# Recurrence of a two-layer decoder: the triangular inverse kept as L x and its transpose, rows and transitions in one product

### What is the reference?

```python
def step(state, inp):
    r_t, w_t, k_t, v_t, kk_t, a_t = inp
    sa = jnp.einsum('bhij,bhj->bhi', state, -kk_t)
    state = (state * w_t[:, :, None, :]
             + sa[..., None] * (kk_t * a_t)[:, :, None, :]
             + v_t[..., :, None] * k_t[..., None, :])
    return state, jnp.einsum('bhij,bhj->bhi', state, r_t)
...
_, y = lax.scan(step, state0, (seq_first(r), seq_first(decay), seq_first(k),
                               seq_first(v), seq_first(kk), seq_first(a)))
```

### Which lines change?

The kernel now carries y, which is L times x, and its transpose, and no x: a level is one product pair, y and its transpose times the block factors that VectorE took from y. The levels are six (the first, of 1, is no longer built beside), and x's transpose is made once at the end by adding the identity on VectorE. The rows `rp` and the transitions `ft` come from one product of double width, for which the turned `bt` is kept beside the scores in `bl`; the identity for `ft` is added by VectorE in place of a product and a ScalarE copy. The first turn takes two whole transposes and four half ones in place of sixteen small products. The order between the levels is adapted in each engine. The diff, cut to its core (the bookkeeping of where each small block lies, the solve and the two last products of `outer` change only in their indices):

```diff
-LEVELS = (2, 4, 8, 16, 32)
+LEVELS = (1, 2, 4, 8, 16, 32)
...
-        bl, kl = sb("bl", [P, 2, NT, 2, C]), sb("kl", [P, 2, NT, 2, C])
-        first = sb("first_factors", [P, 2, 2, NT, C])
-        x0, xt0 = ([first[:, n, h] for h in range(2)] for n in range(2))
-        x, xt = (sb(n, [P, 2, NT, C]) for n in ("x", "xt"))
+        bl, kl = sb("bl", [P, 2, NT, 3, C]), sb("kl", [P, 2, NT, 2, C])
+        yt, xt = (sb(n, [P, 2, NT, C]) for n in ("yt", "xt"))
...
-                        mm(bank[half(b), TB if h == 0 else KB, cols(t)], A[half(h), t, 0, half(b)], bt[half(h), t * P + C * b:t * P + C * b + C],
-                           start=True, stop=True)
-                    for b in range(2):
-                        m = mm(bank[half(1 - b), KB, cols(NT + t)], bt[half(1), t * P + C * b:t * P + C * b + C], A[half(1), t, 0, half(b)],
+                        m = mm(bank[half(b), KB + h, cols(t)], A[half(h), t, 0, half(b)], bt[half(h), t * P + C * b:t * P + C * b + C],
                                start=True, stop=True)
...
-            def product(p, level):
-                if level == 0:
-                    at(pe, p, "xin", 4)
-                else:
-                    at(pe, p, "x", level)
-                for t, h, b in paired:
-                    given = x0[h][half(b), t] if level == 0 else x[half(b), slot(h, t, level - 1), t]
-                    m = mm(bank[side(h, b, t, level), A0 + slot(h, t, level), cols(t)], bl[half(b), h, t, 0], given, start=True, stop=True)
-                m.then_inc(s["g_mm"], 1)
             def update(p, level):
                 at(pe, p, "g", level + 1)
-                if level:
-                    at(pe, p, "xt", level)
+                if level == 0:
+                    at(pe, p, "bl", 2)
+                    at(pe, p - 2, "yadd", 1)
                 else:
-                    at(pe, p - 2, "yadd", 1)
-                turned = lambda t, h, on: xt0[h][on, t] if level == 0 else xt[on, t % 2, 2 * h + t // 2]
+                    at(pe, p, "yt", level)
+                turned = lambda t, h, on: bl[on, h, t, 0] if level == 0 else yt[on, h, t]
                 if level < LAST - 1:
-                    for t, h, b in paired:
-                        on, n = side(h, b, t, level), slot(h, t, level)
-                        m = mm(bank[half(b), A0 + n, cols(t)], turned(t, h, on), blocks[on, level, n, t], start=True, stop=True)
-                    m.then_inc(s["x_mm"], 1)
-                to = DB if level < LAST - 1 else A0
-                for t, h, b in paired:
-                    on, n = side(h, b, t, level), slot(h, t, level)
-                    m = mm(bank[side(h, b, t, level + 1), to + t % 2, cols(2 * h + t // 2)], blocks[on, level, n, t], turned(t, h, on),
-                           start=True, stop=True)
-                m.then_inc(s["xt_mm"], 1)
+                    for t in range(NT):
+                        for b, h in quarters:
+                            on, to = side(h, b, t, level), side(h, b, t, level + 1)
+                            m = mm(bank[to, A0 + h, cols(t)], turned(t, h, on), blocks[on, level, h, t], start=True, stop=True)
+                    m.then_inc(s["y_lv"], 1)
+                    for t in range(NT):
+                        for b, h in quarters:
+                            on, to = side(h, b, t, level), side(h, b, t, level + 1)
+                            m = mm(bank[to, DB + h, cols(t)], blocks[on, level, h, t], turned(t, h, on), start=True, stop=True)
+                else:
+                    for t, h, b in crossed:
+                        on, to = side(h, b, t, level), side(h, b, t, LAST)
+                        m = mm(bank[to, A0 + (h ^ t % 2), cols(t)], blocks[on, level, h, t], turned(t, h, on), start=True, stop=True)
+                m.then_inc(s["yt_mm"], 1)
             def turn(p, n):
                 if n == 0:
                     for t in range(NT):
-                        for h in range(2):
+                        a, at0 = ar[p % 2][:, t, 0], (t % 2 * 2 + t // 2) * P
+                        if t % 2 == 0:
+                            m = nc.tensor.transpose(bank[:, TB, at0:at0 + P], a, core.ident[:])
+                        else:
                             for b in range(2):
-                                at0 = t * P + C * slot(h, t, LAST)
-                                m = mm(bank[side(h, b, t, LAST), TB, at0:at0 + C], ar[p % 2][:, t, 0, half(b)], core.ident[:, half(h)],
-                                       start=True, stop=True)
+                                m = mm(bank[side(0, b, t, LAST), TB, at0:at0 + P], a[:, half(b)], core.ident[:], start=True, stop=True)
...
             def outer(p):
-                V_, B_, K_ = vtok[p % 2], btok, ktok
+                V_, K_ = vtok[p % 2], ktok
                 at(pe, p, "au0", 1)
                 at(pe, p, "au1", 1)
                 at(pe, p, "tok", 3)
                 for t in range(NT):
                     for b, h in quarters:
-                        m = mm(bank[half(h), A0 + b, cols(t)], au[slot(h, t, LAST)][half(b), t, 0:C], bl[half(b), h, t, 1], start=True, stop=True)
+                        m = mm(bank[half(h), A0 + b, t * P:(t + 1) * P], au[t % 2][half(b), place(h, t), 0:C], bl[half(b), h, t, 1:3],
+                               start=True, stop=True)
                 m.then_inc(s["rp_mm"], 1)
-                for t in range(NT):
-                    for b, h in quarters:
-                        mm(bank[half(h), A0 + b, cols(NT + t)], au[slot(h, t, LAST)][half(b), t, 0:C], B_[half(b), t, half(h)], start=True, stop=False)
-                    for b, h in quarters:
-                        m = mm(bank[half(h), A0 + b, cols(NT + t)], i64[half(b)], i64[half(b)], start=False, stop=True)
-                m.then_inc(s["f_mm"], 1)
...
             def step(p):
                 ahead = p + 1 < ND
                 scores(p)
-                product(p, 0)
+                update(p, 0)
                 chain(p - 1, 1)
                 lak_v(p)
-                update(p, 0)
+                update(p, 1)
                 if ahead:
                     rates(p + 1)
-                product(p, 1)
                 turn(p, 0)
-                update(p, 1)
                 chain(p - 1, 2)
+                update(p, 2)
                 if ahead:
                     key_norm(p + 1)
-                product(p, 2)
                 turn(p, 1)
                 chain(p - 1, 3)
-                update(p, 2)
+                update(p, 3)
                 if ahead:
                     gate(p + 1, 0)
-                product(p, 3)
-                if ahead:
                     gate(p + 1, 1)
+                chain(p - 1, 4)
+                update(p, 4)
                 variance(p - 2, P0)
-                chain(p - 1, 4)
-                update(p, 3)
                 turn(p, 2)
                 chain(p - 1, 5)
-                product(p, 4)
                 if ahead:
                     values(p + 1)
                 chain(p - 1, 6)
-                update(p, 4)
+                update(p, 5)
                 carried(p - 1, range(1, NC_))
                 solve(p)
...
                 if n == 0:
-                    A(aw[:, :, :, 0], bank[:, TB].rearrange("p (t h c) -> p h t c", t=NT, h=2), ACT.Copy).then_inc(s["tok"], 1)
+                    A(aw[:, :, :, 0], bank[:, TB].rearrange("p (n u c) -> p n u c", n=2, c=C), ACT.Copy).then_inc(s["tok"], 1)
                 else:
-                    A(line((btok, ktok)[n - 1][:]), bank[:, TB], ACT.Copy).then_inc(s["tok"], 1)
+                    A(bl[:, :, :, 2] if n == 1 else ktok[:].rearrange("p t (h c) -> p h t c", h=2),
+                      bank[:, TB].rearrange("p (t h c) -> p h t c", t=NT, h=2), ACT.Copy).then_inc(s["tok"], 1)
...
-            def update(p, level):
-                if level < LAST - 1:
-                    at(act, p, "x_mm", level + 1)
-                    A(x[:].rearrange("p n t c -> p n (t c)"), bank[:, A0:A1 + 1, HALF], ACT.Copy).then_inc(s["x"], 1)
-                at(act, p, "xt_mm", level + 1)
-                source = bank[:, DB:EB + 1, HALF] if level < LAST - 1 else bank[:, A0:A1 + 1, HALF]
-                A(xt[:].rearrange("p n t c -> p n (t c)"), source, ACT.Copy).then_inc(s["xt"], 1)
+            def turned_product(p, level):
+                at(act, p, "yt_mm", level)
+                A(yt[:].rearrange("p h t c -> p h (t c)"), bank[:, DB:EB + 1, HALF], ACT.Copy).then_inc(s["yt"], 1)
...
-                at(act, p, "f_mm", 1)
-                A(ft[:].rearrange("p (t b) c -> p b t c", b=2), parity_banks(slice(A0, A1 + 1), slice(NT * C, T)), ACT.Copy).then_inc(s["f"], 1)
...
+            def factor(p, level, products):
+                if p == 0 and level == 0:
+                    dve.wait_ge(s["filled"], 1)
+                mask = merge[:, level].bitcast(mybir.dt.uint32).rearrange("p (n t c) -> p n t c", n=1, t=1).to_broadcast([P, 2, NT, C])
```

(122 more changed lines are left out.)

### Where does the old version spend its time?

One profiled execution on the slowest core, in us unless ns is written; L12 is line 12 of the kernel. 1 busy time (PEld: TensorE's weight loads), 2 busy tenths in 40 slices (PEclk: granted clock), 3 DMA queues, 4 the chain that ended last, 5 costly groups with the idle time before them and its releaser, 6 DMA issues. The chain is left out here.

```text
span 2431.9 us, 43778 instructions
## 1 busy us (share of the span) xinstructions
PE 2323.0 (96%) x17576; PEld 1901.3 (78%) x17576; DVE 1498.8 (62%) x2100; ACT 678.5 (28%) x1307; POOL 446.4 (18%) x281
## 2 busy tenths in 40 slices
PE   7999998997888899999999999999999999999999
PEld 5888886785666678888888888888778887888887
DVE  6646567854556666555575565657777675655654
ACT  3101014535666531010023310101566552100001
POOL 3302032002011232121230221213200002212211
PEclk9999999998999999999999999999999899999999
DMA  4333323441111033333265242333300003333322
GB/s 142 95 95 100 90 87 95 144 127 49 35 33 29 4 104 101 101 92 104 78 184 149 87 120 87 104 88 103 96 1 15 14 1 97 94 102 89 104 82 74
DMA packets 371392, 206.52 MB, mean 85 GB/s; under 512 B 18400, under 2 KB 360352, under 8 KB 371232
## 3 DMA queue, kind: packets, MB, share of 16 engines
q1 hardware_dynamic: 364752, 192.11, 27.7%
q10 hardware_dynamic: 6480, 12.13, 1.4%
HBM read 192.61 MB, written 11.60 MB: 84 GB/s over the span
## 5 line engine op out<-in xcount | busy, mean ns | idle before, releaser
L162 PE MATMUL bank_b<-hhi_b,w_hi_b 128*128 128x512 f32 x872 | 345.6, 396 | 0.0
L164 PE MATMUL bank_b<-hhi_b,w_lo_b 128*128 128x512 f32 x872 | 339.5, 389 | 0.0
L163 PE MATMUL bank_b<-hlo_b,w_hi_b 128*128 128x512 f32 x872 | 339.3, 389 | 0.0
L151 DVE TENSOR_TENSOR w_lo_b<-w_raw,w_hi_b 128x1024 fp32r<-128x1024 f32 (+1 forms) x162 | 287.9, 1777 | 5.6
L162 PE MATMUL bank_a<-hhi_a,w_hi_a 128*128 128x512 f32 x480 | 188.6, 393 | 7.8 <-DVE hlo_a L582 7.8
L163 PEld LDWEIGHTS bank_b<-hlo_b,w_hi_b 128*128 128x128 f32 x872 | 163.7, 188 | 36.8 <-issue 3.4
L162 PEld LDWEIGHTS bank_b<-hhi_b,w_hi_b 128*128 128x128 f32 x872 | 163.7, 188 | 36.6 <-issue 3.4
L164 PEld LDWEIGHTS bank_b<-hhi_b,w_lo_b 128*128 128x128 f32 x872 | 163.7, 188 | 34.4
L163 PE MATMUL bank_a<-hlo_a,w_hi_a 128*128 128x512 f32 x480 | 187.7, 391 | 0.0
L164 PE MATMUL bank_a<-hhi_a,w_lo_a 128*128 128x512 f32 x480 | 187.5, 391 | 0.0
L467 ACT ACTIVATE gated_b<-gsc_b 128x512 f32<-128x512 f32 x44 | 27.9, 633 | 495.2 <-DVE gsc_b L378 495.2
(11 more groups left out here) (413 smaller groups left out, 4811.0 us busy)
## 6 DMA issues: line engine op xcount, KB each, us to landing
w_raw<-in_ffn_w_gate_dram SPq DMA_DIRECT2D x88, 512.0 KB, 3.9
w_raw<-in_ffn_w_up_dram SPq DMA_DIRECT2D x88, 512.0 KB, 3.9
w_raw<-in_ffn_w_down_dram SPq DMA_DIRECT2D x64, 512.0 KB, 3.7
w_raw<-in_ffn_w_down_dram SPq DMA_DIRECT2D x32, 384.0 KB, 3.3
w_raw<-in_rw_w_rkv_dram SPq DMA_DIRECT2D x24, 512.0 KB, 3.8
w_raw<-in_kv_w_dram SPq DMA_DIRECT2D x12, 512.0 KB, 4.8
w_raw<-in_rw_w_o_dram SPq DMA_DIRECT2D x8, 512.0 KB, 6.2
w_raw<-in_nsa_w_q_dram SPq DMA_DIRECT2D x8, 512.0 KB, 3.8
```

Source lines behind the costliest of these rows:

```text
L151: nc.vector.tensor_tensor(lo, raw, fp(hi), ALU.subtract).then_inc(s["w_ready"], 1)
L162: nc.tensor.matmul(out, whi, hi, start=first, stop=False)
L163: nc.tensor.matmul(out, whi, lo, start=False, stop=False)
L164: return nc.tensor.matmul(out, wlo, hi, start=False, stop=last)
```

### What were the times without the change?

| what | value |
| --- | --- |
| median of 3 runs | 2434.89 us (2434.05 to 2435.67) |
| the profiled execution | 2433.7 us |
| its span in the profile | 2431.9 us, 43778 instructions |
| TensorE (PE) busy | 2323.0 us, 96% |
| VectorE (DVE) busy | 1498.8 us, 62% |
| ScalarE (ACT) busy | 678.5 us, 28% |
| GpSimd (POOL) busy | 446.4 us, 18% |
| from 704 to 736 us, in the recurrence | PE 28.66, DVE 21.64, ACT 21.91, POOL 6.60 us of 32 |

### Faster or slower?

New time over old: 0.9898, so faster.

The kernel after takes 2410.2 us (median of 4 runs, 2408.38 to 2411.45) beside 2435.25 us for the kernel before in the same comparison: a ratio of 0.9898, with a 95% interval of 0.9882 to 0.9914, or 24.8 us by the ratio. The profiled execution took 2411.45 us.

A forecast was written before the change was run, and what follows sets the result against it. It took the inverse as bound by TensorE's own work and the stretch behind the solve by VectorE. Savings of 4.2 us, less hidden work and VectorE delays, plus fewer gaps, netted 2.9 us a pair, 23 us for eight: 2412 us (2398 to 2424).

The forecast's parts named there:

- What bounds the recurrence: Inverse in the recurrence: bound by TensorE's own work; stretch behind the solve: bound by VectorE, whose rows release the next scores.
- Three product phases fewer: Inverse: 5 product phases and 9 updates a pair become 11 updates, sparing TensorE 2.2 us at 0.73 us a phase.
- The eight score products fewer: Scores of each pair: eight TensorE products go, saving 0.4 us.
- The first turn: First turn in each pair: the changed transposes save TensorE about 0.5 us.
- Rows and transitions in one product: Behind the solve: dropping separate transition products and identities saves 1.5 us less 0.4 us for double width, giving 1.1 us.
- The identity additions on VectorE: VectorE: two additions of 0.69 us each; one replaces a 0.60 us ScalarE copy but delays the next rows some 0.5 us.
- Normalization ahead of the solved values: VectorE around the solve: an addition pushes normalization back, so the solved values are evicted later, perhaps 0.4 us a pair lost.
- Fewer "issue" gaps: TensorE in the recurrence: fewer instructions spare some of its issue gaps, put at 0.5 us a pair.
- 4.2 us a pair: Sum of TensorE savings; about 1 us lies behind the solve, where VectorE sets the pace, and cannot show: 3.3 us left.

### Why was the prediction right, and where a step was wrong?

The prediction was 2412 us (2398 to 2424) and the time is 2410.2 us. Point by point:

- **What bounds the recurrence.** It said that the inverse is bound by TensorE's own in-order work, because the waits of one pair are filled with the work of its neighbours. This held. The main cause of the gain is that TensorE's in-order list became shorter, and it was tested. TensorE's busy time in the recurrence fell from 224.5 to 197.1 us, its idle time rose from 33.6 to 38.7 us, and the stretch became 22.2 us shorter. With three phases of sixteen products put back that nobody waits for, the kernel took 2428.08 us, some 19 us more; the trace shows 11.1 us of it in the recurrence, where the added products by their own length are 11.6 us. With each trip over VectorE made 0.75 us longer instead, 30 us in all, it took 2418.03 us, some 9 us more. Six pairs with a like clock lost 3.8 us of 22.5 us added, and the last pair, which has nothing to fill its waits with, lost 5.2 us between its scores and its solve.
- **Three product phases fewer, 2.2 us a pair.** The sum held, its price only by luck. From start to next start, in comparable pairs, 14 phases took 8.4 us before and 11 took 6.2 us after. The prediction priced a phase at 0.73 us, the length of its row to the end of the last product; start to start it is 0.60 us before and 0.56 us after. So three fewer are 1.7 to 1.8 us, and the rest is that the phases left are a little shorter, which was not foreseen. The eight score products fewer were priced at 0.4 us; in the middle pairs TensorE's busy time for the scores went from 3.2 us, in two pieces around an "issue" gap, to 2.4 us.
- **The first turn, 0.5 us saved.** Wrong, and put down without a row behind it. From its start to the next product the turn took 1.08 us before and 1.26 us after in nearly every pair. Sixteen small products (32 instructions of 64 columns) cost less than two whole transposes and four half ones (10 instructions of 128 columns): 0.034 us an instruction before, 0.126 us after. The turn lost 0.2 us in place of saving 0.5.
- **Rows and transitions in one product: 1.1 us of TensorE work, hidden behind the solve.** Wrong in size and in where it shows. From the first row product to the one behind the transitions it was 1.56 us before and 1.03 us after, so 0.53 us. And it does show: with the separate products, the identity on TensorE and ScalarE's copy of the transitions put back, the kernel took 2416.8 us, about 7.8 us more than after, a third of the gain. Of that, 2.2 us were traced to the stretch behind the solve, where VectorE waited 1.00 us for ScalarE's copy in the first pairs. Another part are more "issue" gaps of TensorE (26.9 us in place of 15.9), whose cause stays open.
- **The identity additions on VectorE, 0.5 us a pair lost before the next scores.** Wrong. From the row products to the next scores it was 4.9 us before; it is 4.4 us in the first three pairs and 5.0 us in the others. Operations queued back to back on VectorE start 0.60 us apart, and the waits for ScalarE's copy (1.00 us in the first pairs, 0.20 us in the others) and for the bonus sum (0.33 us), which stood in that list before, are gone. Here an addition that took the place of waits cost nothing.
- **Normalization ahead of the solved values, 0.4 us lost.** Right on average: the time from solve to row products stayed 2.1 us in the first three pairs, which have no normalization, and went to 2.6 us in the five that have.
- **Fewer "issue" gaps, 0.5 us a pair.** Mis-sized: 17.7 us before and 15.9 after over the whole recurrence, 0.2 us a pair.
- **Not foreseen.** TensorE's waits for ScalarE grew from 5.6 to 10.1 us, most of it the next pair's values behind the copy of the turned keys (7.0 us in seven pairs), and those for VectorE from 10.0 to 12.6 us. TensorE's clock was also granted at half in stretches where it had not been before; the longest cost 3.0 us (below).

The forecast of 2.9 us a pair against 2.8 measured is thus partly luck. The prediction took 4.2 us a pair out of TensorE's work and gave 1.3 us of it back; in the traces TensorE is busy 3.4 us less a pair and idles 0.6 us more. Both terms were set too high, by 0.8 and 0.7 us, and the errors cancel. (By its own terms 4.2 less about 1 is 3.2 us, not the 3.3 that it went on with, which changes nothing here.) The kernel after also had less clock: 17.0 us at half in place of 5.6, of which one stretch cost 3.0 us. At the clock of the kernel before it would have gained at least 0.4 us a pair more, an estimate from that one stretch.

### What carries over to other kernels?

Where an in-order engine fills one unit's waits with its neighbours' work, price a change by the work it takes from that engine, start to start, and not by the number of trips it saves; the last unit, which has nothing to fill with, behaves the other way. Work taken out of such a list also takes out filler, so look for the wait that it covered: here the copy of the turned keys, which had a product in front. Price a product by rows of its own form, start to start, and not by the number of instructions: ten large ones (1.26 us) replaced 32 small ones (1.08 us) and were slower. And before two traces are compared, set their granted clocks side by side: one stretch at half clock, present in one kernel and not in the other, hid 3.0 us of what it cost to put the separate products back.

### What did the hardware show that was not expected?

**VectorE beside GpSimd.** A VectorE product of two SBUF operands (L1354, 128x512) took 0.68 us in the first three pairs, where GpSimd was idle, and 1.48 us in the later ones, where a GpSimd operation of 1.27 us ran; the one behind it on GpSimd took 1.61 us in place of 1.27. An operation on 8 columns went from 0.17 to 1.05 us beside a GpSimd subtraction. The kernel before has the same figures (0.68 and 1.48, 0.17 and 1.06), but there the small one cost nothing; now TensorE waits 0.72 us behind it. The Trainium skill, GPSIMD Engine Reference, Specifications, says that GpSimd shares its SBUF interfaces with VectorE and that they contend when VectorE has two SBUF inputs or runs in a two-port mode. By that rule, the first operation agrees with these rows; in which mode the small one ran, no run here shows.

**TensorE's clock.** The windows view of the kernel after (busy us of each engine with its instruction count, then granted clock, DMA share, GB/s):

```profile
671.00:679.00 8.00, 8.00 (x108) 4.45 (x100) 1.03 (x2) 4.25 (x7) 1.28 (x1) 0.57 0.18 53
696.80:728.00 31.20, 25.07 (x764) 18.67 (x764) 21.69 (x37) 19.31 (x33) 6.93 (x5) 1.00 0.12 34
```

From about 672 to 678 us the granted clock was half (1.2 GHz of 2.4). Just before, TensorE had stood for 1.25 us at an "issue" gap (to 670.72) within a stretch in which it also waited for VectorE and ScalarE. From the next pair's rates to the turn of `bt`, the same work took 7.47 us, where two pairs later at full clock it took 4.47 us: 3.0 us lost. Three shorter stretches at half clock follow near 760, 791 and 822 us, while the kernel before had none between 585 and 844 us. The Trainium skill, TensorE: Matmul & The Clock Gate, What's actually happening, says that "the default state is throttled, and activity releases the throttle". The kernel after, idle for 38.7 of 235.9 us where the kernel before was for 33.6 of 258.1, was slowed more often, which agrees. But no run here varied that alone, and the kernel with rows and transitions apart had no such stretch between 585 and 820 us although it idled more (42.3 of 239.7 us). So what exactly sets one off stays open.
